# Selected keys: transposes placed behind the products in each TensorE slot, ScalarE's copy behind its ReLUs

## Chip, cores and metric

The kernel runs on one core of one Trainium2 chip. The metric is the device time of one execution in microseconds; three runs of the kernel before gave a median of 6667.58 us (6666.86 to 6669.77).

## What is computed

The reference is one step of a hybrid decoder layer with three head groups over 4096 prompt tokens (and 64 sampled ones). The change touches one group only, the sparse attention of the prompt. Cut to what matters:

```python
dots  = einsum('nthd,nsd->ntsh', qi, ki) * IDX_DIM ** -0.5         # 8 index heads
score = einsum('ntsh,nth->nts', relu(dots), wi) * IDX_HEADS ** -0.5
score = where(arange(L) <= pos_q, score, -inf)
_, sel = top_k(score, 256)                                         # 256 keys of each query
s = einsum('ntkgd,ntjkd->ntkgj', qg, k[sel]) * HEAD_DIM ** -0.5    # 6 heads
p = softmax(where(sel <= pos_q, s, -inf))
out = einsum('ntkgj,ntjkd->ntkgd', p, v[sel])
```

## The kernel before

The kernel is six stages one after the other. The one that changes is `attend_sparse`, which runs from about 2604 to 5826 us of the span. Each engine has its own instruction stream, and counting semaphores order the streams against each other. Nothing is scheduled by a tool: the order of the `for` loops below is the order on the engine.

There are 32 query tiles of 128 queries, with six heads each, so 192 "heads" `n`, and tile `n // 6`. Head `n` of tile `t` has `t // 4 + 1` chunks of 512 keys, 1 to 8. Instead of gathering keys, the kernel adds a bias that is zero for the selected keys and very negative for the others. Work is laid out in slots `(n, g)`, one for each chunk. In slot `(n, g)`, number `s`:

- TensorE computes the score product of head `n`, chunk `g` (`scores`, L980), one or two index products for the tile two further on (`index`, L989), four transposes of the exponentials of head `n - 2`, chunk `g` (`turn`, L1006, into `p_TP`), and the value products of the slot before (`values(s - 1)`, L1016), which need the transposes of slot `s - 1` copied out.
- ScalarE copies the transposes from `p_TP` to `p_PT` (`pT_out`, L1054), evicts a finished head (`out`, L1091), takes exponentials of head `n - 1` (`exps`, L1046, up to 1024 keys, in even `g`), applies ReLU to the index products (`relus`, L1063), and in four slots of each tile makes one pass over all index scores of the next tile (`statistic`, L1072, L1076, and twice L1081).
- VectorE adds the bias to the scores (`biased`, L1131, with the row minimum in `p_mc`), sums the weighted index scores (`add_index`, L1161, L1164), and does one of 14 search parts of the next tile in some slots (`part`): passes over all its keys, eight of them counts (L1198), with short dependent instructions between. In the first slot of a head it also makes `inverse(n - 2)`, the reciprocal of the softmax sum (L1143, L1148). At a tile's end, `finish` reads back a flag and releases the next tile's statistics (L1315, semaphore `picked`).

The score and the index products share four PSUM banks `p_SC` in a ring; TensorE may not start a product until VectorE's `biased` or ScalarE's ReLU has released the bank used four products before. `p_TP`, `p_PT` and `p_OP` have two buffers each, `p_relu` three, `p_S` three. These waits tie the three engines:

```python
def values(n, g):
    pe.wait_ge(pT_ready, m + 1)          # the copy of this chunk, by ScalarE
def exps(n, big):
    act.wait_ge(max_ready, n + 1)        # VectorE, last biased of the head
    act.wait_ge(inv_ready, n - 1)        # VectorE, inverse of head n - 2
def inverse(n):
    dve.wait_ge(exp_done, first_exp[n + 1])
    dve.wait_ge(o_out, n - 1)            # ScalarE, out of head n - 2
```

Of the kernel before, what the change touches and what calls it, by code (L numbers as in the profile page):

```python
# [747 lines left out]
def attend_sparse(nc, ins, outs, scr):  # L748
# [4 lines left out]
    LOOK = 2  # L753
# [7 lines left out]
    def blocks(t, c):  # L761
        return width(t, c) // P
# [22 lines left out]
    def turned_at(s):  # L785
        return turned[s] if 0 <= s < len(turned) else None
# [22 lines left out]
    def ends_here(n, g):  # L809
        s, ns = place[n, g]  # L810
        return 2 <= n // HEADS + 1 < NT and s == ns - 1
# [23 lines left out]
    with ExitStack() as ctx:  # L835
# [130 lines left out]
        def _(pe):  # L966
# [25 lines left out]
            def count_undone(t):  # L992
                to = bank(ring["U", t])
                pe.wait_ge(asked, t - 1)
                pe.matmul(to[0:1, 0:1], col[:, BAD:BAD + 1], col[:, BAD:BAD + 1], start=True, stop=True)\
                    .then_inc(s_ready, 1)

            def turn(n, g):
                m = first_chunk[n] + g
                if g == 0:  # L1000
                    pe.wait_ge(exp_done, first_exp[n + 1])
                if m >= 2:
                    pe.wait_ge(pT_ready, m - 1)
                for b in range(blocks(tile_of(n), g)):
                    c0 = 512 * g + b * P
                    mm = pe.transpose(TP[m % 2][:, b, :], S[:, n % 3, c0:c0 + P], ident[:, :])  # L1006
                mm.then_inc(p_turned, 1)
# [14 lines left out]
            for _ in range(12):  # L1022
                pe.matmul(OP[0][:, :], ikT[:, 0:P], ikT[:, 0:512], start=True, stop=True)
            for s, (n, g) in enumerate(in_order):
                if turned_at(s):
                    turn(*turned_at(s))
                if n < NH and g < n_chunks(tile_of(n)):
                    scores(n, g)
                for t, k in index_share(n, g):
                    index(t, k)  # L1030
                if asks_here(n, g):
                    count_undone(n // HEADS + 1)
                if turned_at(s - 1):
                    values(*turned_at(s - 1))
            values(*turned_at(len(in_order) - 1))
# [2 lines left out]
        def _(act):  # L1038
# [55 lines left out]
            def out_if_last(at):  # L1094
                if at and at[1] == n_chunks(tile_of(at[0])) - 1:
                    out(at[0])

            for s, (n, g) in enumerate(in_order):
                if turned_at(s):
                    pT_out(*turned_at(s))  # L1100
                out_if_last(turned_at(s - 2))
                if 1 <= n <= NH and g % 2 == 0 and g < n_chunks(tile_of(n - 1)):
                    exps(n - 1, g // 2)
                for t, k in index_share(n, g):
                    relus(t, k)
                for i in parts_here(n, g):
                    if i < 4:
                        statistic(n // HEADS + 1, i)
            for s in range(len(in_order) - 2, len(in_order)):
                out_if_last(turned_at(s))  # L1110

        @block.vector
        def _(dve):
# [207 lines left out]
            for n in range(NH + LOOK):  # L1321
                for g in range(slots_of(n)):
                    if n < NH and g < n_chunks(tile_of(n)):
                        biased(n, g)
                    if g == 0 and n >= LOOK:
                        inverse(n - LOOK)
                    for t, k in index_share(n, g):
                        add_index(t, k)
                    for i in parts_here(n, g):
                        part(n // HEADS + 1, i)  # L1330
                    if ends_here(n, g):
                        finish(n // HEADS + 1)
                    if (n, g) == slots[0][-1]:
                        all_seen()
# [851 lines left out]
```

## Time and profile before

| what | value |
|---|---|
| median of three runs | 6667.58 us |
| the profiled execution | 6669.09 us |
| its span, first to last instruction | 6667.2 us |
| TensorE matmuls busy | 5927.4 us (89%) |
| VectorE busy | 3641.5 us (55%) |
| ScalarE busy | 2845.0 us (43%) |
| mean granted TensorE clock | 0.953 of 2.4 GHz |

Busy shares are over all six stages. In a line of the timeline, the first number is the start in us from the span's start, the second the time busy, and the bracket at the end tells how long the engine was idle before it and whose work ended the wait. TensorE runs each float32 product as two matmuls ("x2"); because matmuls overlap, a step's cost is read from start to start, not from the busy time.

### The profile page before, as it was taken

The page shows a single profiled execution, that of the slowest core. Times are in us where ns is not written, and L with a number is a line of the kernel's source. Part 1 is how long each engine was busy: PE and PEld are TensorE (multiplying, and loading weights), DVE is VectorE, ACT ScalarE, POOL GpSimd, SP SyncE. Part 2 cuts the span into 40 slices and gives each one's busy share as a digit, 9 for nine tenths or more (in the row PEclk, how much of TensorE's full clock was granted, in tenths as well). Part 3 has the DMA queues.
Part 4 walks back from the last instruction along what each step waited for, and adds up shares of the span by engine and source line. Part 5 has one row for each costly group of instructions (what it writes and reads, how often), then busy time and mean ns, then how long its engine had stood idle before and what let it go on. Part 6 is the DMA issues. An engine that isn't in the chain of part 4 may idle for free. (4 is left out here: it accounts for less than half of the span.)

```text
span 6667.2 us, 78452 instructions
## 1 busy us (share of the span) xinstructions
PE 5927.4 (89%) x25717; PEld 3521.4 (53%) x25717; DVE 3641.5 (55%) x9535; ACT 2845.0 (43%) x6063; POOL 91.9 (1%) x172
## 2 busy tenths in 40 slices
PE   5999999999899996778888989888988888987998
PEld 2444444444566764445555556555555556743444
DVE  1111111111355555888888888777877777363554
ACT  1222222222354554455556665655655555521332
POOL 0000000000000000000000000000000000000000
PEclk8999999999899998799999999999999999998999
DMA  3111111111500003011100000000000000032443
GB/s 129 42 49 48 44 54 42 50 48 39 152 30 27 35 27 97 25 41 32 28 8 12 12 6 6 12 6 6 6 6 6 6 3 4 14 130 95 151 155 123
DMA packets 215242, 301.89 MB, mean 45 GB/s; under 512 B 38114, under 2 KB 169890, under 8 KB 213730
## 3 DMA queue, kind: packets, MB, share of 16 engines
q1 hardware_dynamic: 202514, 256.85, 12.1%
q0 software_dynamic: 12368, 40.71, 1.6%
q8 instruction: 168, 2.75, 0.2%
q14 instruction: 192, 1.57, 0.1%
HBM read 189.98 MB, written 120.08 MB: 47 GB/s over the span
## 5 line engine op out<-in xcount | busy, mean ns | idle before, releaser
L453 PE MATMUL t_zp<-t_w,t_xT 128*128 128x512 f32 (+1 forms) x3696 | 1442.6, 551 | 42.5 <-DVE t_w L406 42.5
L989 PE MATMUL p_SC<-p_ikT,p_iq 128*128 128x512 f32 (+3 forms) x2272 | 1125.0, 600 | 302.3 <-DVE p_mc L1131 301.4
L1016 PEld LDWEIGHTS p_OP<-p_bv,p_PT 128*128 128x128 f32 x6336 | 881.5, 200 | 396.9 <-issue 352.9
L453 PEld LDWEIGHTS t_zp<-t_w,t_xT 128*128 128x128 f32 x3696 | 662.2, 192 | 778.1 <-issue 735.2
L1063 ACT ACTIVATE p_relu<-p_SC 128x512 f32<-128x512 f32 (+3 forms) x1136 | 628.3, 565 | 750.0 <-PE p_SC L989 647.8
L980 PE MATMUL p_SC<-p_bkT,p_bq 128*128 128x512 f32 (+3 forms) x1728 | 860.7, 581 | 60.1 <-DVE p_mc L1131 59.8
L989 PEld LDWEIGHTS p_SC<-p_ikT,p_iq 128*128 128x128 f32 x2272 | 430.8, 200 | 865.9 <-DVE p_mc L1131 467.2
L1016 PE MATMUL p_OP<-p_bv,p_PT 128*128 128x64 f32 x6336 | 844.3, 277 | 10.1 <-ACT p_PT L1054 9.9
L1131 DVE CUSTOM_DVE_ANT_0 p_S<-p_SC,p_bias 128x512 f32<-128x512 f32 (+3 forms) x864 | 553.1, 645 | 311.7 <-PE p_SC L980 245.4
L288 ACT ACTIVATE t_z<-t_zp,t_rstd 128x512 f32<-128x512 f32 (+1 forms) x231 | 146.6, 635 | 1309.8 <-PE t_zp L453 1309.8
L1164 DVE SCALAR_TENSOR_TENSOR p_X<-p_relu,p_iw,p_X 128x1024 f32<-128x1024 f32 (+7 forms) x546 | 608.3, 1114 | 175.8 <-ACT p_relu L1063 167.1
L1054 ACT ACTIVATE p_PT<-p_TP 128x512 f32<-128x512 f32 (+3 forms) x864 | 485.4, 562 | 480.1 <-PE p_TP L1006 478.4
L1198 DVE TENSOR_SCALAR_CACHE_REDUCE p_Y<-p_X,p_col 128x384 bf16<-128x384 f32 (+29 forms) x240 | 609.6, 2540 | 1.0 <-issue 0.3
L1046 ACT ACTIVATE p_S<-p_S,p_negm 128x1024 f32<-128x1024 f32 (+7 forms) x480 | 477.8, 996 | 138.7 <-DVE p_mjunk L1137 101.3
L1006 PE MATMUL p_TP<-p_ident,p_S 128*128 128x128 f32 x3168 | 513.0, 282 | 18.9 <-ACT p_S L1046 18.8
L710 ACT ACTIVATE w_S<-w_S,w_o 128x256 f32<-128x256 f32 (+1 forms) x704 | 338.7, 482 | 416.7 <-DVE w_o L676 416.7
L2062 PE MATMUL f_zp<-f_w,f_mixT 128*128 128x512 f32 x1056 | 470.9, 605 | 0.0
L1006 PEld LDWEIGHTS p_TP<-p_ident,p_S 128*128 128x128 f32 x3168 | 400.0, 162 | 27.4 <-ACT p_S L1046 20.8
L685 DVE COPY w_PT<-w_TP 128x512 f32<-128x512 f32 (+1 forms) x352 | 226.6, 644 | 263.6 <-PE w_TP L620 263.2
L638 PEld LDWEIGHTS w_OP<-w_v,w_PT 128*128 128x128 f32 x2052 | 250.6, 191 | 158.5 <-DVE w_PT L685 158.5
L2062 PEld LDWEIGHTS f_zp<-f_w,f_mixT 128*128 128x128 f32 x1056 | 203.6, 196 | 244.9 <-issue 244.9
L386 DVE COPY t_qT<-t_tp 128x512 f32<-128x512 f32 (+1 forms) x132 | 81.4, 654 | 447.8 <-PE t_tp L439 447.2
(250 smaller groups left out, 5312.1 us busy)
## 6 DMA issues: line engine op xcount, KB each, us to landing
scr_qkT<-t_qT SPq DMA_DIRECT2D x33, 960.0 KB, 3.7
scr_part<-w_o POOLq DMA_DIRECT2D x96, 198.0 KB, 2.2
f_part<-scr_part SPq DMA_DIRECT2D x32, 594.0 KB, 4.7
t_x<-in_x_prompt SPq DMA_DIRECT2D x32, 512.0 KB, 3.7
f_gate<-scr_gate SPq DMA_DIRECT2D x32, 512.0 KB, 7.3
f_x<-in_x_prompt SPq DMA_DIRECT2D x32, 512.0 KB, 3.3
out_y_p<-f_y POOLq DMA_DIRECT2D x32, 512.0 KB, 6.5
p_iq<-scr_qkT SPq DMA_DIRECT2D x120, 128.0 KB, 2.8
```

Source lines behind the costliest of these rows:

```text
L453: mm = pe.matmul(zp[(NZ * p + c) % 2][:, 0:n], xT[:, p, k, :], w[:, k, a:a + n], start=(k == 0), stop=(k == KD - 1))
L980: pe.matmul(bank(ring["B", n, g])[:, 0:w], bq[:, t % 2, n % HEADS, :], bkT[:, 512 * g:512 * g + w], start=True, stop=True).then_inc(s_read ...
L989: pe.matmul(bank(ring["I", t, k])[:, 0:w], iq[:, t % 2, h, :], ikT[:, 512 * c:512 * c + w], start=True, stop=True).then_inc(s_ready, 1)
L1006: mm = pe.transpose(TP[m % 2][:, b, :], S[:, n % 3, c0:c0 + P], ident[:, :])
L1016: mm = pe.matmul(OP[n % 2][:, 0:HD], PT[:, m % 2, b, :], bv[:, 4 * g + b, s * HD:(s + 1) * HD], start=(g == 0 and b == 0), stop=(last and ...
L1046: act.activation(S[:, n % 3, a:b], S[:, n % 3, a:b], ACT.Exp, scale=-1.0, bias=negm[:, p:p + 1], accum_out=lparts[:, p, big:big + 1]).then ...
L1054: act.activation(PT[:, m % 2, 0:nb, :], TP[m % 2][:, 0:nb, :], ACT.Copy).then_inc(pT_ready, 1)
L1063: act.activation(relu[:, j % 3, 512 * (c % 2):512 * (c % 2) + w], SC[r % 4][:, 0:w], ACT.Relu, scale=0.5)\
L1131: dve.tensor_tensor_reduce(S[:, n % 3, cols], SC[r % 4][:, 0:w], bias[:, cols], -SCALE, -FAR, ALU.add, ALU.min, mc[:, p, g:g + 1]).then_in ...
L1164: dve.scalar_tensor_tensor(x, r, w, x, ALU.mult, ALU.add).then_inc(idx_added, 1)
L1198: link(dve.tensor_scalar(G[:, 0:L], X[:, t % 2, 0:L], c(W + 1), None, ALU.is_gt, ALU.add, accum_out=c(CNT)))
L2062: mm = pe.matmul(zp[2 * p + i][:, :], mixT[:, p, k * P:(k + 1) * P], w[:, k, i * 512:(i + 1) * 512], start=(k == 0), stop=(k == KD - 1))
```

## The change

Only the order inside a slot changes. On TensorE the transposes of slot `s` move from the slot's start to behind its products, directly ahead of `values(s - 1)`. On ScalarE `pT_out(s)` and `out` move from the slot's start to its end, behind exponentials, ReLUs and statistics. On VectorE `inverse` moves behind `add_index` and the search part. No instruction is added or removed, and no wait changes its count.

```diff
@@ TensorE
             for s, (n, g) in enumerate(in_order):
-                if turned_at(s):
-                    turn(*turned_at(s))
                 if n < NH and g < n_chunks(tile_of(n)):
                     scores(n, g)
                 for t, k in index_share(n, g):
                     index(t, k)
                 if asks_here(n, g):
                     count_undone(n // HEADS + 1)
+                if turned_at(s):
+                    turn(*turned_at(s))
                 if turned_at(s - 1):
                     values(*turned_at(s - 1))
@@ ScalarE
             for s, (n, g) in enumerate(in_order):
-                if turned_at(s):
-                    pT_out(*turned_at(s))
-                out_if_last(turned_at(s - 2))
                 if 1 <= n <= NH and g % 2 == 0 and g < n_chunks(tile_of(n - 1)):
                     exps(n - 1, g // 2)
                 for t, k in index_share(n, g):
...
                 for i in parts_here(n, g):
                     if i < 4:
                         statistic(n // HEADS + 1, i)
+                if turned_at(s):
+                    pT_out(*turned_at(s))
+                out_if_last(turned_at(s - 2))
@@ VectorE
                     if n < NH and g < n_chunks(tile_of(n)):
                         biased(n, g)
-                    if g == 0 and n >= LOOK:
-                        inverse(n - LOOK)
                     for t, k in index_share(n, g):
                         add_index(t, k)
                     for i in parts_here(n, g):
                         part(n // HEADS + 1, i)
+                    if g == 0 and n >= LOOK:
+                        inverse(n - LOOK)
```

TensorE at the start of the tile with index 26, before: L980 and L989 are products, L1016 values, L1006 transposes, L995 the tile's one-column flag product. The slot that begins the tile is the one from the first L1006.

```order
L995 MATMUL p_SC<-p_col 1x1
L1016 MATMUL p_OP<-p_bv,p_PT 128x64 x4
L1006 MATMUL p_TP<-p_ident,p_S 128x128 x4
L980 MATMUL p_SC<-p_bkT,p_bq 128x512
L989 MATMUL p_SC<-p_ikT,p_iq 128x512
L1016 MATMUL p_OP<-p_bv,p_PT 128x64 x2
L1006 MATMUL p_TP<-p_ident,p_S 128x128 x4
L980 MATMUL p_SC<-p_bkT,p_bq 128x512
L989 MATMUL p_SC<-p_ikT,p_iq 128x512 x2
L1016 MATMUL p_OP<-p_bv,p_PT 128x64 x4
```

The same place on TensorE now:

```order
L995 MATMUL p_SC<-p_col 1x1
L1006 MATMUL p_TP<-p_ident,p_S 128x128 x2
L1016 MATMUL p_OP<-p_bv,p_PT 128x64 x4
L980 MATMUL p_SC<-p_bkT,p_bq 128x512
L989 MATMUL p_SC<-p_ikT,p_iq 128x512
L1006 MATMUL p_TP<-p_ident,p_S 128x128 x4
L1016 MATMUL p_OP<-p_bv,p_PT 128x64 x2
L980 MATMUL p_SC<-p_bkT,p_bq 128x512
L989 MATMUL p_SC<-p_ikT,p_iq 128x512 x2
L1006 MATMUL p_TP<-p_ident,p_S 128x128 x4
```

The groups keep their sizes, and transposes and values have changed places between two groups of products: values of slot `s - 1` used to run ahead of the transposes of slot `s + 1`, and now run behind those of slot `s`.

ScalarE at the same place, before: L1054 is the copy of the transposes, L1046 the exponentials, L1063 the ReLUs, L1091 a head's eviction, L1072 and L1076 the first two statistics passes.

```order
L1054 ACTIVATE p_PT<-p_TP 128x512
L1046 ACTIVATE p_S,p_lparts<-p_S,p_negm 128x1024
L1063 ACTIVATE p_relu<-p_SC 128x512
L1072 ACTIVATE p_Y,p_col<-p_X 128x3584
L1054 ACTIVATE p_PT<-p_TP 128x512
L1091 ACTIVATE p_o<-p_OP,p_linv 128x64
L1063 ACTIVATE p_relu<-p_SC 128x512 x2
L1054 ACTIVATE p_PT<-p_TP 128x512
L1046 ACTIVATE p_S,p_lparts<-p_S,p_negm 128x1024
L1063 ACTIVATE p_relu<-p_SC 128x512
L1076 ACTIVATE p_Y,p_col<-p_X,p_col 128x3584
```

ScalarE now:

```order
L1054 ACTIVATE p_PT<-p_TP 128x256
L1046 ACTIVATE p_S,p_lparts<-p_S,p_negm 128x1024
L1063 ACTIVATE p_relu<-p_SC 128x512
L1072 ACTIVATE p_Y,p_col<-p_X 128x3584
L1054 ACTIVATE p_PT<-p_TP 128x512
L1063 ACTIVATE p_relu<-p_SC 128x512 x2
L1054 ACTIVATE p_PT<-p_TP 128x512
L1091 ACTIVATE p_o<-p_OP,p_linv 128x64
L1046 ACTIVATE p_S,p_lparts<-p_S,p_negm 128x1024
L1063 ACTIVATE p_relu<-p_SC 128x512
L1076 ACTIVATE p_Y,p_col<-p_X,p_col 128x3584
```

The kinds of instruction follow each other as before, but the copy behind L1072 was that of the next slot, and is now that of the slot in which L1072 stands: each copy has moved behind one more slot's ReLUs and statistics. The eviction L1091 comes a slot's work later.

VectorE in the last slot of the tile with index 1, where a head has a single slot, before:

```order
L1137 TENSOR_SCALAR p_mjunk,p_negm<-p_mc 128x1
L1143 TENSOR_SCALAR p_ljunk,p_lsum<-p_lparts 128x1
L1148 RECIPROCAL p_linv<-p_lsum 128x1
L1164 SCALAR_TENSOR_TENSOR p_X<-p_relu,p_iw,p_X 128x512 x2
L1242 TENSOR_SCALAR p_bias<-p_Y 128x384
L1304 CAST p_undone<-p_SC 1x1
```

VectorE there now:

```order
L1137 TENSOR_SCALAR p_mjunk,p_negm<-p_mc 128x1
L1164 SCALAR_TENSOR_TENSOR p_X<-p_relu,p_iw,p_X 128x512 x2
L1242 TENSOR_SCALAR p_bias<-p_Y 128x384
L1143 TENSOR_SCALAR p_ljunk,p_lsum<-p_lparts 128x1
L1148 RECIPROCAL p_linv<-p_lsum 128x1
L1304 CAST p_undone<-p_SC 1x1
```

The reciprocal of the softmax sum stands behind the slot's search part instead of ahead of its index sums.

## Rows read from the trace of the kernel before

**Rows 1.** The page: span and TensorE's busy time.

```profile
span 6667.2 us, 78452 instructions
PE 5927.4 (89%) x25717; PEld 3521.4 (53%) x25717; DVE 3641.5 (55%) x9535; ACT 2845.0 (43%) x6063; POOL 91.9 (1%) x172
```

**Rows 2.** Two stretches of the stage: length, busy time of each engine, granted clock.

```profile
2604.00:2711.00 107.00, 68.33 (x244) 41.37 (x243) 86.92 (x408) 48.16 (x142) 0.00 (x0) 0.78 0.26 71
...
4230.00:5571.00 1341.00, 1201.81 (x5705) 773.28 (x5705) 1023.30 (x2024) 777.10 (x1346) 0.00 (x0) 0.96 0.02 6
```

**Rows 3.** The stage's waits, 2604 to 5826: waiter, releaser, total us, times, longest.

```profile
ACT p_PT L1054 <- PE p_TP L1006: 478.4, 612, 3.5
...
PE p_SC L989 <- DVE p_mc L1131: 301.4, 168, 5.2
DVE p_S L1131 <- PE p_SC L980: 245.4, 172, 18.2
DVE p_X L1164 <- ACT p_relu L1063: 167.1, 192, 2.9
...
ACT p_S L1046 <- DVE p_linv L1148: 37.1, 9, 7.6
...
PE p_TP L1006 <- ACT p_S L1046: 18.8, 8, 4.8
```

**Rows 4.** Timeline around the second statistics pass of a large tile.

```profile
4883.06 0.61 PE L1006 MATMUL p_TP<-p_ident,p_S 128*128 128x128 f32 x4
...
4883.51 1.02 PE L980 MATMUL p_SC<-p_bkT,p_bq 128*128 128x512 f32 x2
...
4883.83 3.31 ACT L1076 ACTIVATE p_Y<-p_X,p_col 128x3584 bf16<-128x3584 f32 x1
...
4884.37 1.88 PE L989 MATMUL p_SC<-p_ikT,p_iq 128*128 128x512 f32 x4
...
4886.08 1.00 PE L1016 MATMUL p_OP<-p_bv,p_PT 128*128 128x64 f32 x8
...
4886.92 0.61 PE L1006 MATMUL p_TP<-p_ident,p_S 128*128 128x128 f32 x4
...
4887.09 0.62 ACT L1054 ACTIVATE p_PT<-p_TP 128x512 f32<-128x512 f32 x1
...
4888.87 1.13 PE L989 MATMUL p_SC<-p_ikT,p_iq 128*128 128x512 f32 x2 [0.48 <-DVE p_mc L1131]
```

**Rows 5.** Timeline around the first statistics pass of the same tile.

```profile
4876.93 3.19 ACT L1072 ACTIVATE p_Y<-p_X 128x3584 bf16<-128x3584 f32 x1 [1.16 <-DVEq L1315]
...
4878.75 1.00 PE L1016 MATMUL p_OP<-p_bv,p_PT 128*128 128x64 f32 x8
...
4880.12 0.58 ACT L1054 ACTIVATE p_PT<-p_TP 128x512 f32<-128x512 f32 x1
```

**Rows 6.** Timeline: an index product, its ReLU and its sum.

```profile
4017.13 0.59 PE L989 MATMUL p_SC<-p_ikT,p_iq 128*128 128x256 f32 x2
...
4018.15 0.37 ACT L1063 ACTIVATE p_relu<-p_SC 128x256 f32<-128x256 f32 x1
...
4018.56 1.02 DVE L1164 SCALAR_TENSOR_TENSOR p_X<-p_relu,p_iw,p_X 128x768 f32<-128x768 f32 x1 [0.38 <-ACT p_relu L1063]
```

**Rows 7.** Timeline of a one-slot head.

```profile
2678.72 0.56 DVE L1131 CUSTOM_DVE_ANT_0 p_S<-p_SC,p_bias 128x384 f32<-128x384 f32 x1
...
2679.88 0.88 DVE L1164 SCALAR_TENSOR_TENSOR p_X<-p_relu,p_iw,p_X 128x640 f32<-128x640 f32 x1
2680.04 0.62 ACT L1046 ACTIVATE p_S<-p_S,p_negm 128x384 f32<-128x384 f32 x1 [5.07 <-DVE p_linv L1148]
...
2681.52 0.77 ACT L1063 ACTIVATE p_relu<-p_SC 128x512 f32<-128x512 f32 x2 [0.77 <-PE p_SC L989]
```

**Rows 8.** Timeline: values that waited for a copy, last tile searched.

```profile
5583.40 1.97 PE L1016 MATMUL p_OP<-p_bv,p_PT 128*128 128x64 f32 x8 [3.94 <-ACT p_PT L1054]
```

**Rows 9.** Timeline: a product behind a long wait.

```profile
4940.21 2.08 PE L989 MATMUL p_SC<-p_ikT,p_iq 128*128 128x512 f32 x2 [2.81 <-DVE p_mc L1131]
```

## Prediction

> **What bounds it.** I began with the page: TensorE has matmuls in flight for 89% of the span [rows 1], so only its gaps and its order can matter. Next I cut the stage into stretches. In its largest stretch, 4230 to 5571, TensorE is busy 1202 of 1341 us and VectorE 1023 [rows 2]; neither is full, and each stands still for the other in turn. The table of waits says how [rows 3]: TensorE's index products wait 301.4 us for VectorE to free a PSUM bank (168 times, while VectorE makes a long search pass), VectorE waits 245.4 us for a score product and 167.1 us for a ReLU. ScalarE waits 478.4 us for transposes, 612 times, but it has time to spare. The reader is to see a stage bound by TensorE in light slots and by VectorE in slots with a long pass, with ScalarE behind both. Only what moves one of the first two can move the time. In the first 107 us, where a head has one slot, VectorE is busy 87 us and TensorE 68 [rows 2]: there VectorE is the bound.
>
> **What the reordering really does.** The slots follow each other without a barrier, so the order is a circle. Before it reads products, values, transposes, products; now products, transposes, values, products. Between two groups of products lies the same work, so the bank waits see the same spacing, and products are not started any sooner against VectorE. From start to start, with no wait between: transposes 0.45 us (4883.06 to 4883.51), a score product 0.86 (to 4884.37), two index products 1.71 (to 4886.08), values 0.84 (to 4886.92) [rows 4]. What has changed is how far a copy is from its user. Before, between the transposes of slot s and values(s) stood two groups of products, one values and one more transposes. Now it is one group of products, one values and one transposes. ScalarE's copy, for its part, now stands behind the ReLUs and the statistics pass of its own slot.
>
> **Ordinary slots: nothing lost.** Call the end of the products of slot s zero. Values(s) now comes due at 0.45 + 0.84 + 2.57 + 0.45 = 4.3 us in the long slots of rows 4, or 3.5 us with one index product. The last ReLU and the copy take about 0.6 us each, so the copy is there at some 1.4 to 1.6 us. Two microseconds are spare. That cover goes when something of more than 2 us stands ahead of the copy.
>
> **Statistics passes: the loss.** In [rows 4] the second pass runs 4883.83 to 4887.09 and the copy behind it 0.62 us, to 4887.71. That copy is now the one for which values(s) waits. Values(s) would be due at 4886.08 + 0.45 = 4886.53: a stall of 1.18 us, with the next products queued behind it. The next index product stands at 4888.87 after a bank wait of 0.48 [rows 4], which swallows that much. In [rows 5] the first pass, itself held 1.16 us by the end of VectorE's previous tile, lets its copy end at 4880.70; values at 4878.75 would be due at 4879.20: 1.50 us. Together 2.68 us, and with about 0.5 to 0.9 us swallowed by bank waits I keep 0.69 of it. A pass takes 3.31 us for 3584 keys, so 0.118 us less for each tile of 128 keys lower. The first stall is gone 13 tiles lower, the second 10. Summed over the tiles up to the last but one: 0.118 x (1 + ... + 16) = 16.0 and 0.118 x (1 + ... + 13) = 10.7, together 26.7 raw, 18 kept. **+18 us.** The third and fourth passes (L1081) run beside one of VectorE's counts, which is longer than they are and blocks TensorE by the bank ring anyway; I cost them at nothing. If that cover fails they cost as much as the others: up to +27 more. If all is swallowed, the whole term is 0.
>
> **A rule against this term.** Part 4 of "TensorE: Matmul & The Clock Gate" in the Trainium skill gives about 275 ns for a transpose in a kernel's context. Taken as time on the engine, four would be 1.1 us, and as the second group of transposes also stands ahead of values(s), the stalls above would shrink by 0.65 us each and the term to about +6 us. The trace has the same duration but starts four in 0.45 us, since they overlap; the sum goes by the trace.
>
> **The last searched tile** has no index products to fill the slots. Values already waited 3.94 us for a copy, and its eight matmuls then took 1.97 us instead of 1.00, which is the lower of the two clock levels [rows 8, 4]. The waiting values now stand one slot earlier, so one slot of work (0.84 + 0.45 + 0.86 = 2.15 us) that ran ahead of the wait runs behind it, at the low clock in up to 4.3 us; the second pass adds less. **+4.5 us** (2 to 9).
>
> **Heads with one slot.** Exps(n) waits for inverse(n - 2). Before, that reciprocal came right behind `biased`, and exponentials and ReLUs ran under VectorE's search parts: ScalarE had waited 5.07 us and began at 2680.04, 1.3 us after `biased` began [rows 7]; nine such waits make 37.1 us [rows 3]. Now the reciprocal ends the slot. The exponential (0.62 and 0.1 to read its sum) and one ReLU of 0.6 fall behind it, 1.35 us, while VectorE needs only 2679.88 - 2678.72 = 1.16 us less some 0.35 for the moved instructions until it asks for that ReLU [rows 7]. VectorE, the bound here, then waits 0.55 us a slot: 18 slots with search parts make 10 us. In the first six heads inverse also waits for `out`, now at ScalarE's slot end; I give 2 us. **+12 us** (4 to 30; if the ReLUs wait for a second product as at 2681.52, each slot costs 1.5 us).
>
> **The reciprocal elsewhere.** Of 11 long passes in each of some 27 tiles, one in about five falls in a head's first slot, some 60. There the 0.35 us used to fill VectorE's wait for a ReLU; now it stands ahead of the next `biased`, on which TensorE's bank depends. Where VectorE had no wait, nothing changes. 60 x 0.35 = 21 at most, 0 at least; a quarter: **+5 us**.
>
> **What is gained.** ScalarE begins its copy about one values group (0.84 us) earlier against TensorE, so exponentials no longer push the ReLU. In [rows 6] the product was out at 4017.72 and its ReLU began at 4018.15, 0.43 us late, and VectorE waited 0.38 us. Of the 192 waits of that kind [rows 3] I counted 61 whose ReLU had started straight behind an exponential. At 0.3 us each, 18 us of VectorE time, of which under half reaches TensorE. **-8 us** (0 to -30, if each also shortens a bank wait twice). Transposes waited 18.8 us for exponentials [rows 3], mostly in the stretch where VectorE is the bound. **-2 us.**
>
> **Sum.** 18 + 4.5 + 12 + 5 - 8 - 2 = 29.5 us on the profiled 6669.09 us gives 6698.6; the median of the runs shown lies 1.5 lower, so 6697 us.
>
> **The rivals.** (1) Faster. ScalarE's waits for transposes, 478.4 us, fall away, ReLUs come on time in every slot, and VectorE starts its passes earlier, so bank waits shrink throughout. If the 61 waits give 0.4 us each to TensorE (24 us) and half the statistics stalls are swallowed (losses 9 + 4.5 + 4): 6662, and with the one-slot heads unharmed and the gain reaching other slots, down to 6645. It decides from about 0.5 us gained per ReLU wait. Against it: 131 of the 192 waits are for products that came late themselves, which the circle leaves alone. Chance 0.17. (2) No change: stalls and gains both vanish in the bank waits, 301.4 us of them. 6667 us, chance 0.2. (3) Much slower through the clock: behind a wait of 2.81 us a product took 2.08 us instead of 1.02 [rows 9]. If the new stalls join bank waits into gaps of that size, some 30 of them cost 1 to 2 us more each, 45 us: 6742. Against it, the stalls worked out are 1.2 to 1.5 us. "TensorE: Matmul & The Clock Gate" in the Trainium skill, Part 1, says likewise that idleness gives back the lower clock. Chance 0.1. My forecast, slower by 14 to 55 us, has 0.53.
>
> **How the numbers follow.** About 0.2% (13 us) is what a measurement of this kernel can tell from no change. Slower 0.53 + 0.1, same 0.2, faster 0.17. The range runs from 6655, halfway into the faster case, to 6735, short of the clock case. Of cases of both signs mine alone would be 6681 to 6722.
>
> **What would show it.** In the changed kernel, ScalarE's wait of L1054 for L1006 should fall from 478.4 us to under 150. TensorE's wait of L1016 for L1054 should rise to some 25 to 50 us, behind L1072 and L1076 in large tiles. ScalarE's wait for p_linv should stay or grow, and the first stretch lengthen by about 12 us. VectorE's wait for ReLUs should fall by 10 to 25 us. I am wrong if L1016 hardly waits, or if the bank waits of L989 fall by more than 30 us, or if the first stretch keeps its 107 us.

## The result, and the profile after

| | before | changed |
|---|---|---|
| median | 6667.22 us (6665.54 to 6669.77, 4 runs) | 6754.71 us (6747.28 to 6761.09, 4 runs) |
| ratio | | 1.013 (1.0113 to 1.0148) |
| span of the profiled execution | 6667.2 us | 6745.4 us |
| mean granted TensorE clock | 0.953 | 0.952 |

The change costs 87.5 us. A second series gave 6750.14 against 6660.51 us, ratio 1.0138 (1.0121 to 1.0155), as expected of it (1.2 to 1.5% slower). The direction was forecast; the loss is three times what the sum said (29.5 us), and the time lies above the forecast range (6655 to 6735 us).

The page of the changed kernel, lines of [rows 1]:

```profile
span 6745.4 us, 78470 instructions
PE 5982.0 (89%) x25717; PEld 3528.3 (52%) x25717; DVE 3643.0 (54%) x9535; ACT 2806.2 (42%) x6063; POOL 92.3 (1%) x172
```

Busy time hardly tells anything: VectorE's is the same, TensorE's is 55 us longer with the same 25717 matmuls. The stage's waits answer to [rows 3]:

```profile
DVE p_S L1131 <- PE p_SC L980: 278.8, 194, 18.3
PE p_SC L989 <- DVE p_mc L1131: 266.5, 144, 6.0
DVE p_X L1164 <- ACT p_relu L1063: 217.3, 221, 3.1
...
ACT p_PT L1054 <- PE p_TP L1006: 107.8, 145, 3.0
ACT p_S L1046 <- DVE p_linv L1148: 79.3, 22, 9.0
PE p_OP L1016 <- ACT p_PT L1054: 72.4, 56, 5.9
```

ScalarE's wait for transposes fell from 478.4 to 107.8 us, and nothing came of it. Two waits that stand on the path grew: values now wait 72.4 us for a copy (9.9 us before, five times, all in the last searched tile), and exponentials wait 79.3 instead of 37.1 us for the reciprocal. VectorE's wait for a score product grew by 33 us; the experiments below show that less than half of this came with the stalled values. TensorE's bank waits fell by 35 us, part of the stalls swallowed.

One stall, as the timeline shows it, in the tile of [rows 4, 5]:

```profile
4930.25 1.02 PE L989 MATMUL p_SC<-p_ikT,p_iq 128*128 128x512 f32 x2
4930.75 3.19 ACT L1072 ACTIVATE p_Y<-p_X 128x3584 bf16<-128x3584 f32 x1 [1.38 <-DVEq L1315]
...
4932.57 0.60 PE L1006 MATMUL p_TP<-p_ident,p_S 128*128 128x128 f32 x4
...
4933.94 0.58 ACT L1054 ACTIVATE p_PT<-p_TP 128x512 f32<-128x512 f32 x1
...
4934.66 1.07 PE L1016 MATMUL p_OP<-p_bv,p_PT 128*128 128x64 f32 x8 [1.48 <-ACT p_PT L1054]
...
4935.57 1.79 PE L980 MATMUL p_SC<-p_bkT,p_bq 128*128 128x512 f32 x2
...
4937.15 1.91 PE L989 MATMUL p_SC<-p_ikT,p_iq 128*128 128x512 f32 x2
4937.40 0.69 DVE L1131 CUSTOM_DVE_ANT_0 p_S<-p_SC,p_bias 128x512 f32<-128x512 f32 x1 [0.83 <-PE p_SC L980]
...
4938.86 0.78 PE L1006 MATMUL p_TP<-p_ident,p_S 128*128 128x128 f32 x4
```

The stall is 1.48 us; 1.50 was forecast. But behind it two products take 1.58 and 1.71 us from start to start, where such a step takes 0.86 at the higher clock [rows 4]: they ran at the lower level, with a granted clock of 0.53 from 4935.57 to 4938.86. The stall cost 1.5 us, and the clock behind it another 1.5 us. VectorE then waits 0.83 us for the late score product.

**Two lengths to compare.** For each profiled execution below, "stage" runs from the start of the first L980 to the start of the last L1131 in the trace, and "rest" from there to the end of the span. Before: 2603.85 to 5796.84, 3193.0 us, rest 870.4. Changed: 3274.0 us, rest 865.3. The whole loss lies in the stage, 81 us in this execution. "Rest" still holds the transposes and values of the last heads; the stage for the sampled tokens follows them.

### The profile page after: what moved, and what is told of

Same layout as the page of the kernel before. It is cut to its first block and busy times, and to the rows that moved or that the text cites. A ratio compares the mean times of both kernels' runs of the same rounds, so it can differ in the third digit from the quotient of the medians.

```text
span 6745.4 us, 78470 instructions
## 1 busy us (share of the span) xinstructions
PE 5982.0 (89%) x25717; PEld 3528.3 (52%) x25717; DVE 3643.0 (54%) x9535; ACT 2806.2 (42%) x6063; POOL 92.3 (1%) x172
## 5 line engine op out<-in xcount | busy, mean ns | idle before, releaser
L989 PE MATMUL p_SC<-p_ikT,p_iq 128*128 128x512 f32 (+3 forms) x2272 | 1125.5, 601 | 267.4 <-DVE p_mc L1131 266.5
L1063 ACT ACTIVATE p_relu<-p_SC 128x512 f32<-128x512 f32 (+3 forms) x1136 | 627.8, 563 | 1134.2 <-PE p_SC L989 1004.1
L980 PE MATMUL p_SC<-p_bkT,p_bq 128*128 128x512 f32 (+3 forms) x1728 | 905.7, 607 | 59.1 <-DVE p_mc L1131 58.4
L1016 PE MATMUL p_OP<-p_bv,p_PT 128*128 128x64 f32 x6336 | 850.7, 278 | 82.2 <-ACT p_PT L1054 72.4
L1016 PEld LDWEIGHTS p_OP<-p_bv,p_PT 128*128 128x128 f32 x6336 | 820.4, 201 | 120.1 <-issue 71.9
L989 PEld LDWEIGHTS p_SC<-p_ikT,p_iq 128*128 128x128 f32 x2272 | 431.9, 200 | 826.3 <-DVE p_mc L1131 413.6
L1131 DVE CUSTOM_DVE_ANT_0 p_S<-p_SC,p_bias 128x512 f32<-128x512 f32 (+3 forms) x864 | 552.8, 644 | 335.7 <-PE p_SC L980 278.8
L1006 PEld LDWEIGHTS p_TP<-p_ident,p_S 128*128 128x128 f32 x3168 | 414.1, 147 | 421.5 <-issue 391.2
L1046 ACT ACTIVATE p_S<-p_S,p_negm 128x1024 f32<-128x1024 f32 (+7 forms) x480 | 480.6, 1001 | 247.2 <-DVE p_mjunk L1137 167.6
L1054 ACT ACTIVATE p_PT<-p_TP 128x512 f32<-128x512 f32 (+3 forms) x864 | 481.9, 558 | 110.1 <-PE p_TP L1006 107.8
L1006 PE MATMUL p_TP<-p_ident,p_S 128*128 128x128 f32 x3168 | 510.1, 282 | 6.0 <-ACT p_S L1046 6.0
```

Source lines behind the costliest of these rows:

```text
L980: pe.matmul(bank(ring["B", n, g])[:, 0:w], bq[:, t % 2, n % HEADS, :], bkT[:, 512 * g:512 * g + w], start=True, stop=True).then_inc(s_read ...
L989: pe.matmul(bank(ring["I", t, k])[:, 0:w], iq[:, t % 2, h, :], ikT[:, 512 * c:512 * c + w], start=True, stop=True).then_inc(s_ready, 1)
L1016: mm = pe.matmul(OP[n % 2][:, 0:HD], PT[:, m % 2, b, :], bv[:, 4 * g + b, s * HD:(s + 1) * HD], start=(g == 0 and b == 0), stop=(last and ...
L1046: act.activation(S[:, n % 3, a:b], S[:, n % 3, a:b], ACT.Exp, scale=-1.0, bias=negm[:, p:p + 1], accum_out=lparts[:, p, big:big + 1]).then ...
L1054: act.activation(PT[:, m % 2, 0:nb, :], TP[m % 2][:, 0:nb, :], ACT.Copy).then_inc(pT_ready, 1)
L1063: act.activation(relu[:, j % 3, 512 * (c % 2):512 * (c % 2) + w], SC[r % 4][:, 0:w], ACT.Relu, scale=0.5)\
```

## The experiments

All kernels in one table. Waits are TensorE's, in us: values for a copy (L1016 for L1054), and index products for a bank (L989 for `biased`). Totals of an experiment are compared with the kernel before of the same series; "one run" gives a single time in us.

| kernel | ratio to before, interval | stage us (to before) | rest us | values | bank |
|---|---|---|---|---|---|
| before | | 3193.0 | 870.4 | 9.9 | 301.4 |
| changed | 1.013 (1.0113, 1.0148) | 3274.0 (+81) | 865.3 | 72.4 | 266.5 |
| changed, second series | 1.0138 (1.0121, 1.0155) | 3277.2 (+84) | 868.4 | 72.6 | 264.8 |
| e1, reciprocal alone | 1.0044 (1.0028, 1.006) | 3221.1 (+28) | 865.5 | 10.0 | 291.1 |
| e11, e1 once more | one run, 6696.05 | 3221.3 (+28) | 870.6 | 9.9 | 290.0 |
| e10, reciprocal ahead of the part | 1.0059 (1.0037, 1.008) | 3203.1 (+10) | 864.2 | 9.9 | 305.5 |
| e12, e10 once more | one run, 6711.25 | 3204.5 (+11) | 901.8 | 9.9 | 306.4 |
| e3, copies ahead of statistics | 1.0082 (1.0059, 1.0106) | 3245.3 (+52) | 898.7 | 16.7 | 304.8 |
| e4, e3 with the reciprocal back | 1.0031 (1.001, 1.0052) | 3205.6 (+13) | 868.4 | 16.3 | 294.9 |
| e9, copies ahead of L1072, L1076 only | 1.0079 (1.0062, 1.0096) | 3236.2 (+43) | 869.4 | 34.5 | 286.0 |
| e8, copies ahead of L1081 only | 1.019 (1.0173, 1.0207) | 3268.8 (+76) | 900.7 | 55.0 | 280.5 |
| e13, e8 once more | one run, 6779.89 | 3268.9 (+76) | 904.7 | 54.9 | 278.7 |
| e7, TensorE's order as before | 1.0148 (1.0131, 1.0165) | 3291.7 (+99) | 869.5 | 101.9 | 256.6 |
| e5, values ahead of transposes | 1.0165 (1.0144, 1.0186) | 3239.1 (+46) | 943.7 | 37.2 | 324.2 |
| e6, before, ReLUs ahead of exponentials | 1.0004 (0.9994, 1.0013) | 3198.3 (+5) | 867.4 | 9.9 | 278.4 |

### e0: what an order costs on TensorE alone

Ahead of the stage, six loops of 40 turns each run the slot's matmuls without any wait, in different orders (this adds work whose results are not used):

```diff
+for order in ("PPVT", "PPTV", "PPT", "PPV", "PPVt", "PPtV"):
+    for _ in range(40):
+        for c in order:   # P product 512, V four 64-column, T four transposes, t four plain 128-column
+            ...
```

> The kernel before, with six loops of 40 turns each put ahead of the stage's first product, on TensorE alone and without waits. P is a 512-column product, V four 64-column products, T four transposes, t the same four as plain 128-column products: PPVT, PPTV, PPT, PPV, PPVt, PPtV. Theory A (the weight load hidden under the last product is now the transposes' short one instead of the values' longer one): PPTV takes about 0.055 us a turn more than PPVT, and PPtV takes the same as PPVt. Theory B (order is free, the loss is all waiting): no pair differs by more than 0.01 us. Theory C (a fixed cost where a 512-column product follows values): PPTV exceeds PPVT by 0.055 us, and PPtV exceeds PPVt by as much. The whole kernel is longer by the loops, some 650 us.

Timeline of the first loop (the order of before) and of the second (the order now); L1026 is P, L1037 V, L1033 T:

```profile
2606.85 1.88 PE L1026 MATMUL p_SC<-p_ikT 128*128 128x512 f32 x4
2608.57 1.00 PE L1037 MATMUL p_OP<-p_ikT 128*128 128x64 f32 x8
2609.41 0.61 PE L1033 MATMUL p_TP<-p_ident,p_ikT 128*128 128x128 f32 x4
2609.85 1.88 PE L1026 MATMUL p_SC<-p_ikT 128*128 128x512 f32 x4
...
2729.85 1.94 PE L1026 MATMUL p_SC<-p_ikT 128*128 128x512 f32 x4
2731.62 0.60 PE L1033 MATMUL p_TP<-p_ident,p_ikT 128*128 128x128 f32 x4
2732.06 1.00 PE L1037 MATMUL p_OP<-p_ikT 128*128 128x64 f32 x8
2732.90 1.94 PE L1026 MATMUL p_SC<-p_ikT 128*128 128x512 f32 x4
```

A turn takes 3.00 us in the old order and 3.05 in the new one; the difference is in the products, 1.77 instead of 1.72 us to the next group. The other loops gave 2.16 (PPT), 2.61 (PPV), 3.50 and 3.50 us (PPVt, PPtV). In PPVt and PPtV, where L1031 is t:

```profile
3065.70 1.00 PE L1037 MATMUL p_OP<-p_ikT 128*128 128x64 f32 x8
3066.53 1.11 PE L1031 MATMUL p_TP<-p_ident,p_ikT 128*128 128x128 f32 x8
3067.48 1.88 PE L1026 MATMUL p_SC<-p_ikT 128*128 128x512 f32 x4
3069.20 1.00 PE L1037 MATMUL p_OP<-p_ikT 128*128 128x64 f32 x8
...
3204.06 1.94 PE L1026 MATMUL p_SC<-p_ikT 128*128 128x512 f32 x4
3205.83 1.05 PE L1031 MATMUL p_TP<-p_ident,p_ikT 128*128 128x128 f32 x8
3206.72 1.00 PE L1037 MATMUL p_OP<-p_ikT 128*128 128x64 f32 x8
```

Products take 1.72 us behind t as behind T, and 1.77 behind V. The group t takes 0.95 us behind V and 0.89 behind P, so both loops come to 3.50. What pays the 0.05 us is the group right behind the 64-column values, products and t alike; transposes in that place pay under 0.01 us. PPT is 1.72 + 0.44, PPV is 1.72 + 0.84 + 0.05. The totals came out as theory A said, but its hidden weight load does not give the 0.05 us in PPV, where the products are followed by the values' own load. Theory C had the place right and PPtV wrong. Why a group behind values pays stays open. The stage's last tile, 48 slots that hold nothing but scores, transposes and values, shows the same in place:

```profile
5697.79:5797.45 99.66, 99.66 (x651) 77.19 (x649) 35.75 (x124) 55.02 (x101) 0.00 (x0) 1.00 0.01 3
```

and in the changed kernel:

```profile
5778.96:5880.76 101.80, 101.80 (x650) 77.06 (x649) 35.82 (x124) 55.02 (x100) 0.00 (x0) 1.00 0.01 3
```

That is 2.1 us, 0.045 a slot, with TensorE busy throughout at the full clock. It is there in e3, e4, e8 and e9 too, and not in e1, e6, e7 and e10, which keep TensorE's old order.

### e1 and e10: the reciprocal alone

e1 is the kernel before with only this edit; e10 puts the reciprocal between the index sums and the search part.

```diff
                     if n < NH and g < n_chunks(tile_of(n)):
                         biased(n, g)
-                    if g == 0 and n >= LOOK:
-                        inverse(n - LOOK)
                     for t, k in index_share(n, g):
                         add_index(t, k)
+                    # e10: inverse here
                     for i in parts_here(n, g):
                         part(n // HEADS + 1, i)
+                    # e1: inverse here
```

> Only VectorE's reciprocal moved. If the one-slot heads carry its cost and nothing else does: 8 to 14 us slower than before, all in the first four tiles. Rival, that it also costs in the heads' first slots elsewhere: 20 to 30 us slower, spread over all tiles.

> The kernel before, with the reciprocal behind the index sums but ahead of the search part. If what costs is that long passes now stand ahead of the reciprocal: within 5 us of before. If it is that it no longer fills VectorE's wait for a ReLU: most of the 29 us that the full move cost, 15 to 30 us slower.

e1 lengthens the stage by 28 us: 9.1 in the first four tiles, 18.7 in tiles 25 to 31, next to nothing in sum between. The rival, a cost elsewhere too, holds, and not the 8 to 14 us of the first four tiles alone. The first four tiles in before, in the changed kernel and in e10, from views of stretches:

```profile
2603.85:2784.58 180.73, 123.74 (x454) 76.10 (x453) 147.95 (x633) 79.20 (x215) 0.00 (x0) 0.79 0.17 48
```

```profile
2606.19:2798.47 192.28, 124.76 (x451) 73.91 (x450) 150.11 (x634) 76.18 (x215) 0.00 (x0) 0.80 0.16 45
```

```profile
2603.51:2785.00 181.49, 119.42 (x454) 74.07 (x453) 148.10 (x633) 78.45 (x215) 0.00 (x0) 0.83 0.17 47
```

The changed kernel loses 11.5 us there; e10, whose reciprocal is ahead of the part but behind the sums, loses 0.8. So it is the part, not the sums, that hurts one-slot heads. The mechanism is the one forecast, seen in the changed kernel:

```profile
2686.29 0.15 DVE L1143 TENSOR_SCALAR_CACHE_REDUCE p_ljunk<-p_lparts 128x1 f32<-128x1 f32 x1
...
2686.56 0.16 DVE L1148 RECIPROCAL p_linv<-p_lsum 128x1 f32<-128x1 f32 x1
2686.70 0.56 DVE L1131 CUSTOM_DVE_ANT_0 p_S<-p_SC,p_bias 128x384 f32<-128x384 f32 x1
2686.82 0.61 ACT L1046 ACTIVATE p_S<-p_S,p_negm 128x384 f32<-128x384 f32 x1 [8.57 <-DVE p_linv L1148]
...
2687.43 0.74 ACT L1063 ACTIVATE p_relu<-p_SC 128x512 f32<-128x512 f32 x2
2688.20 0.88 DVE L1164 SCALAR_TENSOR_TENSOR p_X<-p_relu,p_iw,p_X 128x640 f32<-128x640 f32 x1 [0.65 <-ACT p_relu L1063]
```

ScalarE waits 8.57 us for the reciprocal, then runs exponential and ReLU one after the other while VectorE waits 0.65 us; 0.55 was forecast. Over these four tiles VectorE's waits for a ReLU rise from 1.1 us (3 times) to 11.8 (20 times). In large tiles e1 loses 19 us and e10 9, where I had forecast 5. The 10 us of e10 lie between its two expectations, so neither is the whole cause.

### e3 and e4: copies ahead of the statistics

```diff
+                if turned_at(s):
+                    pT_out(*turned_at(s))
+                out_if_last(turned_at(s - 2))
                 for i in parts_here(n, g):
                     if i < 4:
                         statistic(n // HEADS + 1, i)
-                if turned_at(s):
-                    pT_out(*turned_at(s))
-                out_if_last(turned_at(s - 2))
```

e3 is the changed kernel with this edit; e4 also takes `inverse` back to its old place.

> The changed kernel with the copy and the eviction ahead of the statistics pass of their slot. Theory A (waits behind the statistics cost about 40 us, the order on TensorE about 40 and the reciprocal about 11): 45 to 55 us slower than before, and values wait for copies under 15 us in all. Theory B (all is waiting): 8 to 15 us slower, only the reciprocal left.

> The changed kernel with the copy ahead of the statistics and the reciprocal back in its old place; TensorE has the changed order. If the reciprocal costs 10 to 12 us in the changed order: 40 to 48 us slower than before, against 55 with it moved. If it costs nothing there, 55. If the order on TensorE were free: within 10 us of before.

The values' wait falls from 72.4 to 16.7 us in e3, the stage by 28.7. From e3 to e4 the stage falls by 39.7: in the new order the reciprocal's place costs more than the 28 it costs alone. What is left, the new order on TensorE and the copies behind ReLUs, is 12.6 us. e3 lands where its theory A was (45 to 55 us slower), but with other parts than theory A named, and e4 misses all its ranges, since the reciprocal costs 40 us here and the order 13.

The 12.6 us do not lie in the ordinary slots. By tile, cut at VectorE's L1304 at a tile's end, e4 loses 3.5 us in the first four, 6.6 in the last searched tile and 2.1 in the last; the 26 tiles between lose 0.4 together. In the last searched tile values wait, before and in e4:

```profile
PE p_OP L1016 <- ACT p_PT L1054: 9.9, 5, 3.9
```

```profile
PE p_OP L1016 <- ACT p_PT L1054: 15.4, 7, 4.3
```

In the changed kernel they wait 16.5 us there. So this tile's loss comes from the order, and copies ahead of the statistics do not take it back.

### e9 and e8: which passes

```diff
+                ahead = any(i in (0, 1) for i in parts_here(n, g))   # e9; e8: i in (2, 3)
+                if ahead:
+                    ...   # copy and out, here
                 for i in parts_here(n, g):
                     if i < 4:
                         statistic(n // HEADS + 1, i)
+                if not ahead:
                     ...   # copy and out, as in the changed kernel
```

> The same, in slots with the first or second pass only (L1072, L1076), whose waits are 43 us in the changed kernel. If these carry the loss, as the prediction had it: 25 to 35 us faster than the changed kernel. If the loss lies in all four passes alike: 15 to 20 us faster, and as much in the run for the last two.

> The changed kernel, with the copy and the eviction ahead of the statistics only in slots with the third or fourth pass (L1081). The prediction costed these two at nothing: then the same as the changed kernel, within 5 us, although their 23 us of waits are gone. If TensorE's waits behind them count in full: 15 to 25 us faster than the changed kernel.

Waits of e9, then of e8, both with the 18 us that VectorE waits at the stage's start (its lines have moved down by six):

```profile
DVE p_S L1137 <- PE p_SC L980: 264.1, 178, 18.1
...
PE p_OP L1016 <- ACT p_PT L1054: 34.5, 32, 4.3
```

```profile
DVE p_S L1137 <- PE p_SC L980: 277.4, 196, 18.0
...
PE p_OP L1016 <- ACT p_PT L1054: 55.0, 37, 5.9
```

e9 takes 38 us off both the values' wait and the stage, a little over the 25 to 35 expected. VectorE's wait for scores falls only from 278.8 to 264.1 us, not to the 245.4 of [rows 3]: in e4 it is 251.3 and in e3 265.8, so of the 33 us that it grew some 15 came with the reciprocal and some 13 to 15 with the stalled values. e8 takes 17 us off the values' wait, 5 off the stage, and leaves VectorE waiting 277.4 us. The first two passes carry the loss of this term; the stalls behind the L1081 passes are nearly covered, as the prediction said. The two savings do not add up to e3's (29 against 43), so a split between them is good to some 14 us. e3, which has the copies ahead of all four passes, has even a stage 9 us longer than e9; why isn't known.

By total time e8 was slower than the changed kernel by 34 us, where the same time within 5 us was expected; the stage does not show it.

### e11 to e13: does the stage's length repeat, and where is e8's rest

The kernels of e1, e10 and e8 were run once more.

> The kernel with only the reciprocal moved, a second profiled execution. What is asked is not its total but two lengths in the trace: the sparse stage (first L980 to last L1131; 3193.6 us before, 3221.8 in the first execution of this kernel) and all that lies behind it (869.8 us before, 864.8 in the first execution). Theory A, the reciprocal's place costs the stage its time: stage 3215 to 3230 again. Theory B, the stage itself scatters by tens of us from execution to execution and 28 us was luck: a stage below 3210 or above 3240.

> The kernel before with the reciprocal behind the index sums and ahead of the search part, a second profiled execution. The first had a stage of 3203.7 us, 10 over before, and was the shortest of its five executions (6672.66 of up to 6724.48 us). Theory A: the stage is 3200 to 3208 again, a third of what the place behind the part costs, and longer totals come from behind the stage. Theory B, the loss comes from giving up the old place and not from the long parts ahead: the stage is 3215 to 3230, as with the reciprocal behind the part.

> The changed kernel with the copy ahead of the statistics only in the slots with an L1081 pass, a second profiled execution. The first: stage 3269.4 us (3274.6 in the changed kernel), behind it 900.1 us against 864.6. Theory A, what lies behind the stage is the same program in all these kernels and has two lengths, some 866 and some 899 us, the longer with a granted clock near 0.66 in the first 150 us behind the stage; it has nothing to do with the edit: the stage is 3265 to 3275 again, and the rest is either near 866 or near 899. Theory B, the edit itself makes the total 35 us longer: rest near 866 and a stage above 3295.

The stage repeats to 0.2, 1.4 and 0.1 us (3.2 in the changed kernel), and by groups of four tiles to about 4. The rest does not: e10's was 864.2 and then 901.8 us. So theory A holds three times for the stage, which is a sound measure of an edit in it; the further time is behind it. That the length of the rest has nothing to do with the edit isn't shown. By their totals all five executions of e8's kernel (6775.74 to 6793.31 us) had a long rest and none of the eight of the changed kernel (6747.28 to 6761.09) did, though only copies in the stage ahead differ. The first 150 us behind the stage, in before and in e8:

```profile
5796.84:5946.84 150.00, 119.08 (x627) 66.79 (x626) 76.44 (x223) 40.07 (x109) 3.22 (x5) 0.90 0.35 118
```

```profile
5873.17:6023.17 150.00, 124.52 (x476) 63.97 (x474) 49.31 (x143) 31.27 (x77) 3.22 (x5) 0.66 0.31 109
```

The granted clock is 0.66 instead of 0.90, and in the same time 476 instead of 627 matmuls are done. TensorE's groups by line in that stretch, one product of the sampled tokens' stage in before and in e8:

```profile
L1526 PE MATMUL d_SC<-d_kT,d_iqn 64*64 64x512 f32 x32 | 15.4, 601 | 0.0
```

```profile
L1532 PE MATMUL d_SC<-d_kT,d_iqn 64*64 64x512 f32 x32 | 29.4, 1070 | 0.0
```

TensorE is idle no longer there (25.5 instead of 30.9 us of the 150); these matmuls take nearly twice as long.

### e7: TensorE's order of before, ScalarE's and VectorE's of the change

```diff
             for s, (n, g) in enumerate(in_order):
+                if turned_at(s):
+                    turn(*turned_at(s))
                 if n < NH and g < n_chunks(tile_of(n)):
                     scores(n, g)
...
-                if turned_at(s):
-                    turn(*turned_at(s))
                 if turned_at(s - 1):
                     values(*turned_at(s - 1))
```

> The changed kernel with TensorE's order as before (transposes at the slot's start) and the changed orders on ScalarE and VectorE. A score product then follows transposes again. If a product that follows values costs 0.05 us more in each of 864 slots, up to 47 us come back, less some 20 us for values that are due 0.45 us earlier behind the statistics passes: 50 to 65 us slower than before. If the order on TensorE itself costs nothing: 87 us or more.

The last tile is back at the time of before, so the 0.05 us are given back, but the stage grows by 18 us over the changed kernel, 99 us over before. The 50 to 65 us expected missed, and the 87 or more were expected for an order that costs nothing, which the last tile speaks against. With one group of transposes less between a copy and its values, values wait 101.9 instead of 72.4 us. With ScalarE's copy at the slot's end, the moved transposes help.

### e5: values ahead of transposes

```diff
-                if turned_at(s):
-                    turn(*turned_at(s))
                 if turned_at(s - 1):
                     values(*turned_at(s - 1))
+                if turned_at(s):
+                    turn(*turned_at(s))
```

on top of e4: TensorE's circle is that of before, with the products now standing behind transposes again.

> Copy ahead of statistics, reciprocal back in its old place, and on TensorE values before transposes, both behind the products: products, values, transposes, as the circle was before. Theory A: within 10 us of before, and each two-product slot takes 2.99 us instead of 3.05 again. Theory B: the same as the kernel with transposes first and these waits removed.

Both theories missed. The profiled execution is 119.5 us longer than that of before, and 73 us of this are rest; the stage alone is 46 us longer than before and 33 longer than e4. The copy for values(s - 1) is made from transposes that stand only one group of products ahead: values wait 37.2 us instead of 16.3 (12.9 of it behind the last `biased`, in the rest), and their weight loads 108.2 us instead of 8.1.

### e6: are late ReLUs worth anything

The kernel before with ScalarE's ReLUs ahead of its exponentials:

```diff
-                if 1 <= n <= NH and g % 2 == 0 and g < n_chunks(tile_of(n - 1)):
-                    exps(n - 1, g // 2)
                 for t, k in index_share(n, g):
                     relus(t, k)
+                if 1 <= n <= NH and g % 2 == 0 and g < n_chunks(tile_of(n - 1)):
+                    exps(n - 1, g // 2)
```

> The kernel before with the ReLUs of a slot ahead of its exponentials on ScalarE, nothing else. If exponentials that hold back ReLUs cost VectorE time on the bound, as a term of the prediction had it: 5 to 15 us faster than before. If bank waits swallow it: within 5 us. If the exponentials then come too late for the transposes: slower by 10 us or more, with TensorE's wait of transposes for exponentials well over 19 us.

VectorE's wait for ReLUs falls from 167.1 to 151.5 us, TensorE's bank wait from 301.4 to 278.4, and transposes wait 51.6 instead of 18.8 us for exponentials. The time does not change, 1.0004 (0.9994 to 1.0013); that a gain from the ReLUs is cancelled by the later transposes is possible, and not told apart here.

## Why the prediction was right in sign and a third in size

The stage lengths give one chain: before, e4, e3, changed: 3193.0 + 12.6 + 39.7 + 28.7 = 3274.0. By place, the changed kernel loses 11.5 us in the first four tiles, 7.4 in the last searched one, 2.1 in the last and 60.0 in the 26 between. The forecast for these 26 was 18 + 5 - 8 - 2 = 13 us, and there the sum failed. By the same chain the copies behind statistics cost 26 of these 60 us, the reciprocal 33 and the order 0.4. Three terms were mis-sized: "a quarter" of a bound of 21 us for the reciprocal, the stalls of one tile scaled down by the length of the pass, and a gain of 10 us that didn't come. Against the terms:

- **Statistics passes, +18 forecast, 29 to 38 measured.** Right in place: the values do wait, behind L1072 above all. By what stands directly ahead of the copy on ScalarE, 34.5 of the 72.4 us are behind L1072 (18 times), 22.1 behind L1081 (25), 8.4 behind L1076 (9). Three steps of the sum failed. (1) "0.118 us less for each tile of 128 keys lower": the first pass does not end by its length alone, but starts when VectorE's tile end (L1315) lets it, and that varies. With 2432 keys, nine tiles below [rows 5], values waited 4.50 us (lines below) where the rule gives 0.44. (2) The second pass, 1.18 us forecast in the tile of [rows 4], delayed values by 0.2 us (transposes at 4942.94, values at 4943.56, 0.62 us instead of 0.43): behind a stalled first slot the pass starts earlier against TensorE. (3) The clock had no price, because only gaps of 2.81 us and more had shown the lower level; above, 1.48 us did. If each busy piece of TensorE in the stage is multiplied by the share of the full clock that it was not granted, the sum is 151.7 us before, 154.9 in e9 and 162.9 in the changed kernel (168.7 in its second execution). By this estimate the clock is 8 to 14 of the 38 us. The third rival's mechanism was there, at a quarter to a third of its price of 45 us.

```profile
3728.76 2.23 ACT L1072 ACTIVATE p_Y<-p_X 128x2432 bf16<-128x2432 f32 x1 [3.67 <-DVEq L1315]
...
3731.70 1.94 PE L1016 MATMUL p_OP<-p_bv,p_PT 128*128 128x64 f32 x8 [4.50 <-ACT p_PT L1054]
```

- **The last searched tile, +4.5 forecast (2 to 9), 7.4 measured,** and 6.6 in e4: right in mechanism, the values wait one slot earlier (16.5 instead of 9.9 us).
- **The Trainium skill's figure of about 275 ns for a transpose** ("TensorE: Matmul & The Clock Gate", Part 4), taken as time on the engine, would have made the statistics term about 6 us. The traces decide for the smaller step: e0 places four of them in 0.44 us.
- **The L1081 passes, 0 forecast:** 5 us alone (e8), covered.
- **One-slot heads, +12 forecast, +11.5 measured** in the first four tiles. VectorE's waits for ReLUs grew there by 10.7 us, against 18 x 0.55 = 10 forecast. e1 loses 9.1 us with the reciprocal alone and e10 0.8, so the part behind which it stands is the cause in that order. The chain divides the 11.5 us otherwise: e4, with the reciprocal in its old place, still loses 3.5, the reciprocal then 4.6, and the copies behind statistics 3.4, which the prediction did not look for there. The close number is luck in part.
- **The reciprocal elsewhere, +5 forecast, about 19 measured alone and 33 to 35 in the new order** (39.7 less the 4.6 of the first four tiles, and less 1.7 of the last searched one). "A quarter" of the 60 x 0.35 us was a guess. Alone it reaches nearly the whole of that bound; in the new order it passes it, so the loss is not only 0.35 us ahead of `biased`. VectorE's waits for ReLUs rise from 167.1 to 188.2 us in e1 and from 163.1 to 188.9 from e4 to e3: what used to fill these waits no longer does. Half of e1's loss in large tiles is there in e10 too. Why it is larger with the new order is not settled.
- **ReLUs on time, -8 forecast, 0 measured** (e6, on the kernel before), and the waits rose by 50 us instead of falling. By what the ReLU itself stood behind, those directly behind an exponential did fall, from 49 (28.7 us) to 21 (13.8). Those for products that came late rose from 113 (116.3 us) to 159 (174.3), and those behind another ReLU from 30 (22.2 us) to 41 (29.2). The prediction had counted 61 and 131 in place of these 49 and 143. That the circle leaves the late products alone was wrong; in e4, with copies ahead of the statistics and the reciprocal back, they are still 138 (130.7 us). The -2 for transposes was real (18.8 to 6.0 us) and as invisible.
- **"The order is a circle", 0 forecast, 0.4 measured in the 26 tiles** in which most slots lie, and 2.1 in the last tile. Same work is not same cost: 864 slots x 0.05 us are 43 us of TensorE time, which shows in full only in the last tile, where TensorE never waits; elsewhere other waits must swallow it. The other direction, one more group of transposes between copy and values, is worth what e7 shows.

Of the signs I had named, the longer start of the stage, the wait for p_linv and ScalarE's wait for transposes came out as said. Values waited 72.4 instead of 25 to 50 us, and VectorE's wait for ReLUs rose. Bank waits fell by 35 us, over the 30 that I had set as a sign against me; in e3 and e9, where the stalls are gone in part, they are 304.8 and 286.0 us again, which fits stalls that had come in their place.

Whether the old place of the reciprocal could be kept with copy and eviction behind the statistics wasn't tried. By the waits in the code, in one-slot heads it would wait for an eviction that stands behind statistics that wait for VectorE; if so, the move of the eviction requires that of the reciprocal, the dearest piece. No version beat the kernel before.

## What to carry to other kernels

A wait that falls by 370 us is worth nothing when its engine has time to spare; ask instead what now stands ahead of the one instruction for which the bounding engine waits. Here it paid to put the copy ahead of the first two statistics passes, of which L1072 can start late (38 us); ahead of the two L1081 passes it gained 5 us in one kernel and lost 9 in another. A short instruction that fills a wait is free only there: the reciprocal with its sum, 0.35 us in each of 192 heads, moved behind sums and long parts, cost 28 to 40 us in all. Stalls that hang on another engine's tile end are not extrapolated from one tile; read their row in several. And compare the length of the edited stage apart from the rest, since what lies behind it can differ by 33 us between executions of one kernel.

## What was unexpected of the hardware

- A stall of 1.48 us was followed by two products at the lower clock (1.79 and 1.91 us busy instead of 1.02, at a granted clock of 0.53), so that it cost twice its length. Others of that size left the clock alone: at 5104.46 values waited 1.59 us, and the product behind them took its usual 1.08 us.
- The sampled tokens' stage, the same program in every kernel, takes some 33 us more in some executions (rest 899 to 905 instead of 864 to 871 us, once 944), at a granted clock of 0.65 to 0.66 instead of 0.90 in the first 150 us behind the sparse stage. It happened in e3, both executions of e8's kernel, the second of e10's, and most in e5 (0.52). What decides it isn't known; by the totals, e8's kernel had it in all five executions. It explains why the total ratios of e8, e5 and e10 are larger than the change in their stages.
- A group of two float32 products of 512 columns takes 0.05 us more behind the 64-column value products (1.77 us) than behind transposes or plain 128-column products (1.72 us, e0); in the last tile it is 0.045 us a slot, with one product in each.
